# Attention pairs of a decoder block: order of bank evacuation, weight splits and gate matmuls

### Which function is being tuned?

```python
h = _rmsnorm(x, norm1_g) * (1 + sc1) + sh1          # 1024 tokens x 1024
proj = h @ w_in                                     # q, k, v of 20 heads, gate_a and gate_b
# 20 heads of 64 (8 forgetting, 12 dilated): RMS norm of q and k, softmax(q k^T + bias) v
gate_a = sigmoid(proj[..., OFF_GATE_A:OFF_GATE_B]);  gate_b = sigmoid(proj[..., OFF_GATE_B:N_IN])
merged = gate_a * (ya @ w_branch_a) + gate_b * (yd @ w_branch_b)
x = x + g1 * (merged @ w_out)
h = _rmsnorm(x, norm2_g) * (1 + sc2) + sh2
x = x + g2 * _hier_moe(h, ...)                      # 32 experts, two per token
# sh1, sc1, g1, sh2, sc2, g2 = split(silu(c) @ w_ada + b_ada)
```

### What was edited?

It touches five things. ScalarE's evacuation of the gate bank is taken out of `act_gate` and put directly behind `copies`. On both engines the splits of weights move behind the exponential, or the minimum and the result; on VectorE those that are not at a pair's end move by one unit in the code. The modulation row is written before the first two minima in the pairs 2 to 5. In these pairs six of the 24 gate matmuls ahead of the units are issued before the last `sum_squares`, and the evacuation of their bank goes before the first exponentials. In the pairs 6 to 9 unit 14 gets a triple share of gate matmuls.

```diff
                 ahead, first = (24, 0) if group_of_pair(jp) > 0 else (12, 0)
-            out, emitted = {-1: ahead}, ahead
+            here = 6 if ahead == 24 else 0
+            out, emitted = {-2: here, -1: ahead - here}, ahead
+            share = [0 if u < first else 3 if u == 14 and jp >= 6 else 1 for u in range(16)]
             for u in range(16):
-                target = ahead + (n - ahead) * max(u - first + 1, 0) // (16 - first)
+                target = ahead + (n - ahead) * sum(share[:u + 1]) // sum(share)
...
-                        gate_ends.append((jp, u + 1))
+                        gate_ends.append((jp, u + 1 if u >= 0 else -1))
...
-        def act_gate(jp, u):
+        def act_gate_split(jp, u):
...
+        def act_gate_out(jp, u):
+            act = nc.scalar
             for n in gate_evs.get((jp, u), ()):
... (pe_pair)
             if not early:
+                pe_gate(jp, -2)
                 sum_squares(3)
                 if bg_of.get(j):
                     pe_ada_bg(pe, j)
... (act_pair)
             split(3)
+            act_gate_out(jp, -1)
             if not early:
                 exps(0)
                 exps(1)
             for u in range(16):
                 copies(u)
+                act_gate_out(jp, u)
+                if g < 0 and u in (6, 10, 14):
+                    y_out(act, jp, (u - 6) // 4)
+                if u + 2 < 16:
+                    exps(u + 2)
                 if u in (2, 4, 6, 8) and j + 1 < len(jobs):
                     act_split(act, j + 1, [u // 2 - 1])
...
-                if not (g < 0 and u in (6, 10, 14)):
-                    act_gate(jp, u)
-                if g < 0 and u in (6, 10, 14):
-                    y_out(act, jp, (u - 6) // 4)
-                    act_gate(jp, u)
-                if u + 2 < 16:
-                    exps(u + 2)
-            act_gate(jp, 16)
+                act_gate_split(jp, u)
+            act_gate_out(jp, 16)
+            act_gate_split(jp, 16)
... (dve_pair)
             if not early:
                 norm(3)
                 split(3)
+                dve_ada_bg(dve, j)
             minimum(0)
             minimum(1)
             if early:
                 norm(3)
                 split(3)
-            dve_ada_bg(dve, j)
+                dve_ada_bg(dve, j)
             for u in range(16):
                 copies(u)
-                if u in (2, 4, 6, 8) and j + 1 < len(jobs):
-                    dve_split(dve, j + 1, [u // 2 - 1])
-                if jp == 9 and u in (3, 7, 11):
-                    dve_y_lo(u // 4, Y_EARLY[u // 4])
-                dve_gate(jp, u)
                 turned = g < 0 and u in (6, 10, 14)
                 if u and not turned:
                     result(u - 1)
                 if u + 2 < 16:
                     minimum(u + 2)
+                if u - 1 in (2, 4, 6, 8) and j + 1 < len(jobs):
+                    dve_split(dve, j + 1, [(u - 1) // 2 - 1])
+                if jp == 9 and u - 1 in (3, 7, 11):
+                    dve_y_lo((u - 1) // 4, Y_EARLY[(u - 1) // 4])
+                dve_gate(jp, u - 1)
                 if turned:
                     result(u - 1)
             result(15)
+            dve_gate(jp, 15)
             dve_gate(jp, 16)
```

More of the change, by code:

```diff
@@ L542, in build @@
             gate_groups_before.append(done // 24)
-            for u in range(-1, 16):
+            for u in range(-2, 16):
                 for n in range(done, done + gate_quotas[jp][u]):
                     if n % 12 == 11:
-                        gate_ends.append((jp, u + 1))
+                        gate_ends.append((jp, u + 1 if u >= 0 else -1))
                 done += gate_quotas[jp][u]
@@ L632, in sp_gate @@
                     sp_gate_load(sp, GATE_FOX if jp else 0, s)
-            for u in range(17):
+            for u in range(-1, 17):
                 for c, s in gate_splits.get((jp, u), ()):
```

### What did one profiled run look like?

How to read it: one execution, slowest core, us unless ns; L and a number is a source line. 1 busy time by engine, 2 the same in 40 slices (tenths; PEclk the granted TensorE clock), 3 DMA queues, 4 the chain that set the end, 5 groups by cost and what they waited for, 6 DMA issues and landing times.

```text
span 1964.9 us, 26198 instructions
## 1 busy us (share of the span) xinstructions
PE 1746.7 (89%) x8542; PEld 1403.2 (71%) x8542; DVE 1084.5 (55%) x1720; ACT 955.8 (49%) x1475; POOL 384.6 (20%) x340
## 2 busy tenths in 40 slices
PE   7779999989999889999998799649999999999970
PEld 1657687768677868787877578637788887788760
DVE  1433322342322344333344554568999999999956
ACT  3332423342333133434344522327888888888841
POOL 0062443144400000000000000011332233233215
PEclk9889998989797989998998999769999999999995
DMA  8033143225110320110004441249999999999946
GB/s 318 22 107 91 60 129 95 90 65 160 44 55 29 115 65 17 54 58 8 27 6 145 150 164 43 108 150 341 368 379 368 368 370 373 381 374 372 371 168 251
DMA packets 157172, 336.99 MB, mean 172 GB/s; under 512 B 19107, under 2 KB 79679, under 8 KB 156452
## 3 DMA queue, kind: packets, MB, share of 16 engines
q1 hardware_dynamic: 141512, 300.78, 43.0%
q0 software_dynamic: 15008, 34.94, 5.1%
q10 hardware_dynamic: 572, 0.19, 0.1%
HBM read 313.66 MB, written 38.96 MB: 179 GB/s over the span
## 4 chain that ended last, share of the span: by engine, by line
PE 63%; DVE 10%; DMA 10%; issue 8%; ACT 7%; SPq 2%; POOL 0%; DVEq 0%; POOLq 0%; ACTq 0%
PE bank L1311 18%; PE bank L654 10%; PE bank L589 10%; DMA e_raw<-in_w 6%; PE bank L675 6%; PE bank L854 5%; PE bank L888 5%; DVE e_lo L1299 3%; PE bank L870 2%; ACT e_hi L1293 2%; DMA g_tmp<-d_gate 2%; PE bank L839 2%; SPq L1676 1%; DMA xt<-in_x 1%; PE bank L2140 1%
## 5 line engine op out<-in xcount | busy, mean ns | idle before, releaser
L1299 DVE TENSOR_TENSOR e_lo<-e_raw,e_hi 128x1024 fp32r<-128x1024 f32 x376 | 444.7, 1223 | 22.0 <-ACT e_hi L1293 20.4
L1293 ACT ACTIVATE e_hi<-e_raw 128x1024 fp32r<-128x1024 f32 x384 | 393.9, 1054 | 93.6 <-DMA e_raw<-in_w 75.8
L1311 PE MATMUL bank<-e_hi,xT_hi 128*128 128x512 f32 x512 | 208.2, 407 | 16.1 <-DVE xT_lo L1371 16.1
L1311 PE MATMUL bank<-e_hi,xT_lo 128*128 128x512 f32 x512 | 201.9, 394 | 0.0
L1311 PE MATMUL bank<-e_lo,xT_hi 128*128 128x512 f32 x512 | 201.1, 393 | 0.0
L1497 POOL COPY idx_now<-slot_tok 128x1 int32 (+1 forms) x32 | 16.1, 504 | 737.9 <-DVE slot_tok L1638 705.8
L654 PE MATMUL bank<-h_hi,qk_hi 128*128 128x512 f32 x320 | 139.7, 437 | 5.6 <-DVE qk_lo L459 5.6
L1311 PEld LDWEIGHTS bank<-e_hi,xT_hi 128*128 128x128 f32 x512 | 97.2, 190 | 47.6 <-issue 21.9
L589 PE MATMUL bank<-h_hi,gw_hi 128*128 128x512 f32 x256 | 120.6, 471 | 10.3 <-ACT rs_head L607 5.5
L654 PE MATMUL bank<-h_hi,qk_lo 128*128 128x512 f32 x320 | 126.9, 397 | 0.0
L654 PE MATMUL bank<-h_lo,qk_hi 128*128 128x512 f32 x320 | 126.7, 396 | 0.0
(11 more groups left out here) (295 smaller groups left out, 3908.1 us busy)
## 6 DMA issues: line engine op xcount, KB each, us to landing
e_raw<-in_w SPq DMA_DIRECT2D x384, 512.0 KB, 5.5
bg_w<-in_w_ada POOLq DMA_DIRECT2D x16, 1024.0 KB, 5.6
qk_raw<-in_w_in SPq DMA_DIRECT2D x20, 512.0 KB, 8.0
ada_w<-in_w_ada SPq DMA_DIRECT2D x4, 2048.0 KB, 16.6
gw_raw<-in_w_in SPq DMA_DIRECT2D x32, 256.0 KB, 3.0
g_tmp<-d_gate SPq DMA_DIRECT2D x8, 1024.0 KB, 5.0
y_slot<-d_y SPq DMA_DIRECT2D x16, 512.0 KB, 9.5
xt<-in_x SPq DMA_DIRECT2D x4, 1024.0 KB, 18.4
```

Of the source, the lines that this page charges most:

```text
L1293: A.activation(e_hi[i][:, :, :], e_raw[place % 6][:, :, :], ACT.Copy).then_inc(e_hi_ok, 5 if first and i == 7 else 1)
L1299: V.tensor_tensor(e_lo[i][:, :, :], e_raw[place % 6][:, :, :], e_hi[i][:, :, :].bitcast(F32), ALU.subtract).then_inc(e_lo_ok, 1)
L1311: mm = nc.tensor.matmul(dst, lhs[a], rhs[b], start=first and n == 0, stop=last and n == 2)
```

### How long did it take before?

| | before |
|---|---|
| median of three runs | 1957.58 us |
| profiled execution, its own time | 1966.74 us |
| profiled execution, span | 1964.9 us |
| TensorE (PE) busy, share of the span | 89% |
| VectorE (DVE) busy | 55% |
| ScalarE (ACT) busy | 49% |
| granted TensorE clock, mean | 0.92 |

### What did the forecast say?

The prediction took TensorE to bound the kernel where the change acts; waits of 6, 4, 2 and 6 us sum to 18 us, less 3 us for waits that reappear, giving 1942 us, between 1920 and 1966 us.

### Did it help?

Change in run time: -3.5%.

The changed kernel takes 1891.51 us, the median of four runs (1884.49 to 1895.89), against 1959.74 us for four runs of the kernel before (1951.05 to 1971.13). The ratio is 0.9645, with a 95% interval from 0.9585 to 0.9705: 3.5% faster, about 68 us, where 1942 us were forecast.

A forecast was written before the change was run, and what follows sets the result against it.

The forecast's parts named there:

- the clock: TensorE in the pairs: low clock falls mainly between units; a denser loop may shift time either way by some ten microseconds.
- the closed waits: TensorE in the pairs: waits expected to go, 18 us in sum, less 3 us for waits that reappear elsewhere.
- That TensorE bounds the pairs: In the pairs TensorE is busy 96.3 of a typical hundred us, VectorE and ScalarE under 40 us each.
- The waits that the change aims at: TensorE's waits for gate evacuation, modulation row, last square and results behind splits: 39.1 us, the most these steps can give.
- The products with the values: TensorE waits 17.8 us there, mostly for VectorE results behind a split; a third, 6 us, goes.
- The evacuation of the gate bank ahead of the rest: Gate matmuls wait 9.7 us for their bank's evacuation; putting it ahead of everything but the copies gives some 6 us.
- The early row: Transpositions wait 7.0 us for the modulation row; writing it early in four of six pairs gives 4 us.
- Six gate matmuls ahead of the last square sum: In the norm's gap, where the last square holds sums back for 4.6 us, six gate matmuls give 2 us.
- The way to the other side: Splits behind the exponential may delay copies and hold up transpositions: 0.2 us at each of 88 waits, no gain, 1975 us.

### Why was the prediction wrong?

The main cause of the measured 68 us is TensorE's clock. By span times (1 less the granted clock), averaged over the runs, the low clock cost up to 155.3 us in the kernel before and 102.5 us in the changed one: 52.8 of the 76.5 us between the mean spans (those of the kernel before are over 19 later runs, which is why they differ by more than the 68 us). The other 23.7 us are all else, in the main waits of TensorE that are gone. The forecast was 1942 us, with a range down to 1920 us; 1891.51 us were measured. Two terms of its sum failed: the clock, put at nothing in the sum and at ten microseconds either way, gave 52.8 us, and the closed waits, put at 15 us, gave 23.7.

- **That TensorE bounds the pairs and that only its waits and its clock can be won** held. The ten pairs took 952 us before and 872 us after with the same 4586 matmuls, and what follows them 912.90 and 909.30 us.
- **The waits that the change aims at, 39 us as the most and 15 us as the yield,** were put too low: over all ten pairs, which end at 1052 us and not at the 1000 us where the forecast's rows end, the five groups of TensorE's matmuls with these waits had 43.6 us of idle time before and 16.3 us after, a yield of 27 us. The products with the values gave most: a third of their waits was forecast to go, and of 20.2 us 16.7 went. With the new order of the engines alone, these products' waits for VectorE fell from 13.6 to 2.3 us; TensorE's own last product was not what held these results back, the split in front of them was. The triple share of gate matmuls in unit 14, which the sum had no term for, took another 3.1 us: with the old order kept, the waits for ScalarE's copy of the outputs fell from 4.2 to 1.1 us.
- **The evacuation of the gate bank ahead of the rest, 6 us,** was about right: the gate matmuls' wait for it fell from 10.3 to 2.5 us, and 2.6 us came back as a wait for the split of the gate weights, which now comes later.
- **The early row, 4 us,** failed. With the row alone moved the kernel took 1967.92 us, a ratio of 1.0018 (0.9979 to 1.0057). A wait is put down to what came last; the first exponential came only 0.1 us ahead of the row, and the wait of 1.01 us became one of 0.91 us. In the changed kernel, too, the waits for the row fell by the 4 us, from 7.0 to 3.0, but 2.6 of them came back as waits for an exponential.
- **Six gate matmuls ahead of the last square sum, 2 us,** took in all but 0.4 of the 4.6 us of wait there.
- **The clock, "either way by some ten microseconds",** is the term that failed by its size and by its sign left open. The forecast had read that the low clock falls between the units (471 ns for a gate matmul against 397 ns for one of the projections), but did not add up what it costs there, 77 us of the 952 by the profiled run's stretches of 5 us (19 us of the 872 after; outside the pairs it is 80 and 79 us), nor look at what comes ahead of each fall. Before, the clock fell to half 15 times between 100 and 1052 us, in pair 4 some 2 us after the second wait of a microsecond, and stayed there for 24 us; no wait of TensorE in that pair was over 1.01 us. After, it fell four times between 100 and 972 us and was 1.00 from 147 to 627 us and from 683 to 972 us. That the idle time causes this, and not the order of the work, two pairs of runs show. Filling two waits of each of four pairs with useless matmuls made the kernel before 0.9% faster (0.9871 to 0.9942), with 24.5 us less of low clock and 6.2 us more of all else. Small delays on ScalarE in four pairs of the changed kernel brought 25.0 us of low clock back and took 1921.53 us; the same delays with the idle time filled took 1902.05 us, and the low clock rose by 1.1 us only.
- **The way to the other side, splits that delay the copies,** did not come: the wait of ScalarE for the minima shrank from 137.9 to 90.0 us, and the waits ahead of transpositions came to 7.0 us against 8.5 us before, though 4.0 of them are now for an exponential, 1.4 before.

What stays open: how much of either half of the new order, ScalarE's or VectorE's, the gain needs; neither was tried alone. The new order alone lowered the low clock by 19.2 us, and the early row, the early gate matmuls and the share without it by 21.8, against 52.8 all together; whether the two help each other by these 11.8 us or that is noise, no run shows. Nor does a run show why some pairs keep the full clock with such waits left.

### What carries over to other kernels?

Where TensorE bounds a stage and its mean granted clock is below 1, work out span times (1 less the clock) by stage first, and look at what TensorE did before each fall: idle time there may cost several times its length (about 3 us cost some 25 us more here). Close such waits all in the same stretch, since a single one closed may not be enough (with the row alone moved the ratio was 1.0018), and move matmuls that need nobody, or even useless ones, into what is left. And before taking away the releaser of a wait, look at what comes next behind it.

### What did the runs show of the hardware?

- In a dilated pair of the kernel before, the clock fell behind two waits of 1.0 us that lay some 9 us apart, in stretches with TensorE busy 12.00 and 11.61 of 13 us. In the changed kernel with small delays on ScalarE it stayed at half through a stretch of 13 us in which the engine was busy all the time. Yet in the same pair of the changed kernel it did not fall in a stretch with 11.29 of 13 us busy, where TensorE waited 1.25 us at one place. The length of a wait or the busy time of a stretch alone does not tell.
- Runs of the same kernel differ in the main by this: over 19 runs of the kernel before, the low clock ranged from 144 to 170 us of span times (1 less the clock), with a standard deviation of 9.7 us, and the rest of the time varied by 2.6 us.
- Matmuls that do no useful work were a net gain on the kernel before: 64 of them, 24.5 us less of low clock at the price of 6.2 us of the rest.
